# Rotary key turned in the first projections, no barrier between the two layers, first output products in the local stage, norm vector applied ahead of the root

### What is the reference?

```python
for l in range(DEPTH):                     # DEPTH = 2
    h = rms_norm(x, norm_pre[l]); mem_n = rms_norm(mem, mem_norm[l])
    y = even_layer(...) if l % 2 == 0 else odd_layer(...)
    x = x + rms_norm(y, norm_post[l])

def even_layer(...):
    c_q, c_kv, k_rope, g_mla, q_swa, k_swa, v_swa, g_swa, q_mem, g_mem = split(h @ w_in)
    o_mla = mla_attention(...) * silu(g_mla)       # 8 heads; q and kv from rms_norm(c_q), rms_norm(c_kv); keys end in rope(k_rope)
    o_swa = banded_attention(window=128, sinks, relative bias) * silu(g_swa)
    o_mem = memory_attention(q_mem, mem_n) * silu(g_mem)
    return concat(o_mla, o_swa, o_mem) @ w_out
# odd_layer: compressed, selected and window-512 attention, gated, and memory attention, then @ w_out
```

### Which lines change?

In `p0` the two square sums move behind the product of values and key, the transposes of the key behind them, and the projection of the local keys becomes the last job. VectorE turns the key at the end of its part of `p0`; GpSimd adds the causal mask to the bias and copies the turned key there. `mla` starts without these steps. The first pair of fillers in `swa` computes a second product of unsummed blocks directly after the first, and the sinks are written ahead of the sums. Eight products (four tiles, two halves) of the first output row are done as fillers near the end of `swa`, and their weights are loaded earlier. The semaphores of the two attention stages are cleared ahead of the output block, and the barrier between the layers goes. The products of the next stage that follow the last row of layer one are ordered anew. In the last row of the kernel the norm vector is multiplied in before the root is known, scaling and adding become one pass for each half, and each half has its own store.

```diff
+
+        def copies(bank):
+            nc.scalar.activation(q1, PS[:, bank, :], ACT.Copy, scale=scale)
+            return nc.scalar.activation(g1, PS[:, bank, :], ACT.Copy, scale=scale)
...
+        if direct_second:
+            steps[0].update(act=copies, act_us=1.3)
+            steps[4].update(dve=with_sums(plain(q1, q1), *after[0]))
+            steps[1].update(dve=with_sums(plain(g1, g1), *after[1]))
+            steps[2].update(dve=with_sums(plain(g0, g1), *after[2]))
+            steps[3].update(dve=with_sums(plain(q0, g0), *after[3]))
+            steps = [steps[n] for n in (0, 4, 1, 2, 3, 5, 6)]
...
+        nc.clear_and_free_semaphores(past_signals)
...
-                    for k in range(tiles):
+                    for k in range(0 if t else begun, tiles):
                         if t == 0:
                             pe.wait_ge(wo_in[k], 16 * len(row_runs(k)))
                         for c in range(2):
-                            ins = nc.tensor.matmul(PS[:, 2 * t + c, :], oT[:, k, t * P:(t + 1) * P], wo(k)[:, c * HALF:(c + 1) * HALF],
+                            ins = nc.tensor.matmul(PS[:, row_banks[t][c], :], oT[:, k, t * P:(t + 1) * P], wo(k)[:, c * HALF:(c + 1) * HALF],
...
-                tail(pe, 1)
+                pe.wait_ge(*emptied(18))
+                tail(pe, 0, range(KT))
+                pe.wait_ge(*emptied(19))
+                tail(pe, 1, range(0, 3))
                 transposes(QB - 1)
-                pe.wait_ge(*emptied(20))
-                tail(pe, 0)
+                tail(pe, 1, range(3, KT))
 
...
+                sp.wait_ge(high_done, 3)
+                sp.dma_start(out_dst[(QB - 1) * P:QB * P, hi], yt[:, (QB - 1) % 4, hi]).then_inc(out_done[(QB - 1) % 4], 16)
                 sp.wait_ge(res_done, QB)
-                sp.dma_start(out_dst[(QB - 1) * P:QB * P, :], yt[:, (QB - 1) % 4, :]).then_inc(out_done[(QB - 1) % 4], 16)
+                sp.dma_start(out_dst[(QB - 1) * P:QB * P, lo], yt[:, (QB - 1) % 4, lo]).then_inc(out_done[(QB - 1) % 4], 16)
                 for p in range(4):
...
                     dve.wait_ge(part_sq, p)
                     nc.vector.tensor_scalar(stat2[:, b:b + 1], stat2[:, b:b + 1], 1.0 / D, EPS, ALU.mult, ALU.add)
+                    nc.vector.tensor_tensor(y_b[:, hi], y_b[:, hi], g_w[:, hi], ALU.mult)
                     dve.drain()
                     add_product(6, y_b[:, lo], y_b[:, lo]).then_inc(summed, 1)
+                    dve.drain()
+                    nc.vector.tensor_tensor(sq_w[:, hi], y_b[:, lo], g_w[:, lo], ALU.mult)
                     dve.wait_ge(sq_done, b + 1)
                     nc.vector.scalar_tensor_tensor(out=stat[:, b:b + 1], in0=stat[:, b:b + 1], scalar=1.0 / D, in1=stat2[:, b:b + 1],
                                                    op0=ALU.mult, op1=ALU.add)
                     inverse(b)
-                    scale(y_b, y_b, b, slice(0, D))
-                    add_skip(b)
+                    dve.wait_ge(x_in[b % 2], 16 * (b // 2 + 1))
+                    for cut, src, done in ((hi, y_b[:, hi], high_done), (lo, sq_w[:, hi], res_done)):
+                        nc.vector.scalar_tensor_tensor(out=y_b[:, cut], in0=src, scalar=stat[:, b:b + 1], in1=xt[:, b % 2, cut],
+                                                       op0=ALU.mult, op1=ALU.add).then_inc(done, 1)
...
-    key_part = wsl_t[64:96, KT * P:2 * KT * P]
+    key_part = work[64:96, 7 * SEQ:8 * SEQ]
...
                     nc.vector.scalar_tensor_tensor(out=cqn[:, k, :], in0=cqn[:, k, :], scalar=gq[:, k:k + 1], in1=rs, op0=ALU.mult, op1=ALU.mult)
             else:
                 nc.vector.scalar_tensor_tensor(out=ckvn, in0=ckvn, scalar=gkv, in1=rs, op0=ALU.mult, op1=ALU.mult)
-        dve.drain()
+        dve.wait_ge(key_turned_out, 1)
+        rotary_key(dve)
...
         for h in range(HEADS):
             pool.dma_start(band[:, h * 256:(h + 1) * 256], skewed[:, h * SKEW:h * SKEW + 256]).then_inc(band_in, 16)
+        pool.wait_ge(band_in, 16 * HEADS)
+        own = band[:, :].rearrange("p (h n) -> p h n", h=HEADS)[:, :, P:256]
+        nc.gpsimd.tensor_tensor(own, own, causal.unsqueeze(1).to_broadcast([P, HEADS, P]), ALU.add)
+        pool.drain()
+        pool.wait_ge(key_ready, 1)
+        for hf in range(2):
+            nc.gpsimd.tensor_copy(kset[1][hf][64:96, :], kset[0][hf][64:96, :])
...
-    even_jobs.append((None, square_sums([0, 1]), root_out(rs_q, 256)))
-    even_jobs.append((None, square_sums([2]), root_out(rs_kv, 128)))
+    def key_out(act, ps):
+        nc.scalar.activation(flat2(kr), ps, ACT.Copy).then_inc(key_turned_out, 1)
+        return act.drain()
+
     even_jobs += [(None, distance_bias(h), distance_out(h)) for h in (0, 2, 4, 6)]
     even_jobs.append((lambda slot: [(vk_w[:, :, a:a + n], col_runs(we)[:, :, c:c + n])
                                     for a, c, n in ((0, E_VSWA, P), (P, E_KR, 32), (P + 32, E_KR + 16, 16), (P + 48, E_KR, 16))],
                       values_and_key, swv_out))
+    even_jobs.append((None, square_sums([0, 1]), root_out(rs_q, 256)))
+    even_jobs.append((None, square_sums([2]), root_out(rs_kv, 128)))
+    even_jobs.append((None, key_turned, key_out))
     even_jobs.append((cols(we, (0, E_KSWA, P)), "feat", copy_out(flat2(swk))))
-    even_jobs.append((None, key_turned, copy_out(flat2(kr))))
...
-    def keys_apart(pool):
-        pool.wait_ge(band_in, 16 * HEADS)
-        own = band[:, :].rearrange("p (h n) -> p h n", h=HEADS)[:, :, P:256]
-        nc.gpsimd.tensor_tensor(own, own, causal.unsqueeze(1).to_broadcast([P, HEADS, P]), ALU.add)
-        pool.drain()
-        pool.wait_ge(key_ready, 1)
-        for dst in kset[1]:
-            nc.gpsimd.tensor_tensor(dst[64:96, :], kr[64:96, :], key_part, ALU.add)
-        pool.drain().then_inc(key_part_read, 1)
...
-    attention_stage("mla", [mla_track], mla_plan, mla_jobs, {**mla_roles, "q_s": swa_roles["q_s"], "gate_s": swa_roles["gate_s"]},
+    mla_signals = attention_stage("mla", [mla_track], mla_plan, mla_jobs, {**mla_roles, "q_s": swa_roles["q_s"], "gate_s": swa_roles["gate_s"]},
                     dict(qkv=0, gate=0, q_s=0, gate_s=0), mbufs, lead=3, free_banks=mla_banks,
-                    start_roles=[("q_s", 0), ("gate_s", 0)], also_load=first_pair, setup_pool=keys_apart,
-                    setup_dve=rotary_key, setup_ready=key_ready)
+                    start_roles=[("q_s", 0), ("gate_s", 0)], also_load=first_pair)
...
+    def begun_job(c):
+        def emit(bank, m):
+            nc.tensor.wait_ge(even_out["wo_in"][m], 16 * len(even_rows(m)))
+            return nc.tensor.matmul(PS[:, bank, :], oT[:, m, 0:P], even_wo(m)[:, of_col(c)], start=m == 0, stop=False)
+        return dict(name="begun", role=None, i=0, c=c, mm=BEGUN, us=WIDE_US, emit=emit, end_by=swa_plan["steps"] - 3, not_before=0)
+
+    BEGUN, BEGUN_BANKS = 4, (3, 7)
+    p5_done, sums_done = swa_jobs.index(p5) + 1, len(swa_jobs)
+    swa_jobs += [begun_job(c) for c in range(2)]
+
     def swa_late(sp, bias_done, fill_done, done_n):
-        sp.wait_ge(fill_done, len(swa_jobs))
-        even_out["first"](sp)
+        sp.wait_ge(fill_done, p5_done)
+        even_out["send"](sp, range(BEGUN))
+        sp.wait_ge(fill_done, sums_done)
+        even_out["send"](sp, range(BEGUN, 7))
+
+    def swa_banks(s, job):
+        return [BEGUN_BANKS[job["c"]]] if job["name"] == "begun" else [7, 3]
     swa_stagings = [(None if i < 2 else unit_of(swa_plan, 0, 2 * i - 3, True), lambda i=i: swa_fill(i)) for i in range(PAIRS)]
...
-                          (right_slots[0:6], right_slots[6:12], right_slots[12:18]), (even_left_1, even_left_1, even_left_3), queue["first"], first_halves)
-    nc.clear_and_free_semaphores(layer_sems)
-    nc.all_engine_barrier()
-    layer_sems.clear()
+                          (right_slots[0:6], right_slots[6:12], right_slots[12:18]), (even_left_1, even_left_1, even_left_3), queue["first"], first_halves,
+                          BEGUN, BEGUN_BANKS, mla_signals + swa_signals)
```

More of the change, by code:

```diff
@@ L109, in sb @@
         return ctx.enter_context(nc.sbuf_tensor(name, [P, width], dt))
-    layer_sems = []
     def sem(name):
-        layer_sems.append(nc.alloc_semaphore(name))
-        return layer_sems[-1]
+        return nc.alloc_semaphore(name)
     def kept_sem(name):
@@ L634, in bank_free @@
                 return exped.get(n, math.inf) + SIGNAL_US
+            if not any(jobs[n].get(engine) for engine in ("act", "dve")):
+                return math.inf
             left = [ready.get((n, 0), math.inf) for ready, engine in ((act_ready, "act"), (dve_ready, "dve")) if jobs[n].get(engine)]
@@ L792, in block_sums, with block_jobs @@
                 lambda: nc_engine.tensor_tensor(a21, a11, a21, ALU.subtract), lambda: nc_engine.tensor_tensor(s4, a12, s2, ALU.subtract))
-    def block_jobs(name, i, first_job, lo_hi, sums, right, query, gate, scale, tmp, after):
+    def block_jobs(name, i, first_job, lo_hi, sums, right, query, gate, scale, tmp, after, direct_second):
```

(83 more changed lines are left out.)

### What did one profiled run look like?

One profiled execution on the slowest core, in us unless ns is written; L12 is line 12 of the kernel. 1 busy time (PEld: TensorE's weight loads), 2 busy tenths in 40 slices (PEclk: granted clock), 3 DMA queues, 4 the chain that ended last, 5 costly groups with the idle time before them and its releaser, 6 DMA issues. The chain is left out here.

```text
span 1597.1 us, 21581 instructions
## 1 busy us (share of the span) xinstructions
PE 1541.0 (96%) x7420; PEld 929.5 (58%) x7420; DVE 674.9 (42%) x1892; ACT 592.2 (37%) x1591; POOL 543.6 (34%) x509
## 2 busy tenths in 40 slices
PE   7999999999899999989999999999999999999997
PEld 6665565555455555544444488567667667667443
DVE  3453535443554444452443301235345345444634
ACT  5232445443433333322221212356456456456211
POOL 0012335344523332323000100456456456546400
PEclk9999999999999999999999999999999999999999
DMA  9411100100111111072111903110010010100322
GB/s 273 116 66 39 37 20 6 24 1 1 27 27 27 28 27 27 1 216 87 53 53 39 241 30 81 40 28 15 1 41 15 2 41 15 28 15 2 132 79 79
DMA packets 110581, 82.98 MB, mean 52 GB/s; under 512 B 51408, under 2 KB 99792, under 8 KB 110064
## 3 DMA queue, kind: packets, MB, share of 16 engines
q1 hardware_dynamic: 107776, 71.82, 16.4%
q0 software_dynamic: 2384, 9.08, 2.0%
q10 hardware_dynamic: 288, 0.49, 0.1%
HBM read 68.27 MB, written 11.01 MB: 50 GB/s over the span
## 5 line engine op out<-in xcount | busy, mean ns | idle before, releaser
L1081 POOL TENSOR_SCALAR work_odd<-work_odd 128x64 f32<-128x64 f32 (+8 forms) x224 | 260.0, 1174 | 200.0 <-DVE work_odd L1153 167.3
L1081 POOL TENSOR_SCALAR work<-work 128x256 f32<-128x256 f32 (+7 forms) x160 | 197.8, 1239 | 326.4 <-DVE work L1150 326.1
L776 PE MATMUL PS<-hT,w_slots 128*128 128x512 f32 x544 | 258.9, 594 | 4.1 <-DVE queries L2418 1.8
L1132 DVE CUSTOM_DVE_ANT_0 PS<-PS,work_odd 128x64 f32<-128x64 f32 (+4 forms) x192 | 105.3, 559 | 186.2 <-PE PS L980 176.4
L1042 ACT ACTIVATE work<-PS 128x256 f32<-128x256 f32 (+3 forms) x192 | 80.3, 432 | 248.4 <-PE PS L1008 248.0
L1042 ACT ACTIVATE work_odd<-PS 128x384 f32<-128x384 f32 (+3 forms) x228 | 99.5, 461 | 175.3 <-PE PS L1008 174.3
L980 PE MATMUL PS<-keys,queries 128*128 128x512 f32 (+4 forms) x512 | 138.7, 394 | 0.0
L1051 ACT ACTIVATE work_odd<-PS,work_odd 128x64 f32<-128x64 f32 (+8 forms) x224 | 123.5, 556 | 29.8 <-DVE work_odd L1132 27.9
L776 PEld LDWEIGHTS PS<-hT,w_slots 128*128 128x128 f32 x544 | 92.7, 191 | 65.1 <-issue 64.0
L980 PEld LDWEIGHTS PS<-keys,queries 128*128 128x128 f32 x512 | 84.1, 190 | 51.3 <-issue 39.1
L1051 ACT ACTIVATE work<-PS,work 128x257 f32<-128x257 f32 (+9 forms) x160 | 91.7, 573 | 52.4 <-DVE work L1141 28.3
(11 more groups left out here) (329 smaller groups left out, 2311.7 us busy)
## 6 DMA issues: line engine op xcount, KB each, us to landing
w_slots<-w_mem_kv SPq DMA_DIRECT2D x16, 512.0 KB, 4.4
w_slots<-w_in_odd SPq DMA_DIRECT2D x13, 512.0 KB, 4.0
w_slots<-w_in_even SPq DMA_DIRECT2D x12, 512.0 KB, 4.7
work<-x SPq DMA_DIRECT2D x8, 512.0 KB, 9.0
w_slots<-w_in_even SPq DMA_DIRECT2D x16, 256.0 KB, 4.3
work<-w_out_even SPq DMA_DIRECT2D x8, 512.0 KB, 5.6
work_odd<-x SPq DMA_DIRECT2D x8, 512.0 KB, 4.5
x_scratch<-work_odd SPq DMA_DIRECT2D x8, 512.0 KB, 2.9
```

Of the source, the lines that this page charges most:

```text
L776: return nc.tensor.matmul(PS[:, bank, :], w[:, m, :], hT[:, m, cut], start=m == 0, stop=m == KT - 1)
L1081: ins = nc.gpsimd.tensor_scalar(cut, cut, coef[:, p["col"]:p["col"] + 1], None, ALU.mult)
L1132: ins = nc.vector.tensor_tensor_reduce(out=lg, in0=lg, in1=u["tr"]["bias"](p), scale=1.0, scalar=3e38, op0=ALU.add, op1=ALU.min, accum_out=mn)
```

### How fast was the old version?

| what | value |
|---|---|
| median time | 1600.0 us |
| profiled execution: its own time, span | 1598.92 us, 1597.1 us |
| TensorE busy | 1541.0 us (96%), 7420 matmuls |
| VectorE, ScalarE, GpSimd busy | 674.9, 592.2, 543.6 us |
| granted TensorE clock | 0.996 |
| `p0` ends, `mla` starts | TensorE's last product ends at 142.5, first of `mla` at 143.89 us |
| `p0`: distance bias, values and key | 5.44 us from 99.75, 22.75 us from 105.13 |
| `mla`: turning the key (VectorE) | 1.22, 3.27, 2.35 us, from 143.89 |
| `swa` starts | 416.05 us; TensorE waits 0.87, 0.22, 0.43, 0.77 and 1.49 us up to 428.39 |
| output of layer one | first product at 701.85 us |
| last row of the output | scale 1.28 from 1591.36, add 1.22 from 1592.72, store issued at 1593.97 us |

### What happened to the run time?

Change in run time: +0.37%.

| | before | after |
|---|---|---|
| median time | 1599.72 us (8 runs, 1598.59 to 1602.82) | 1606.55 us (8 runs, 1604.39 to 1607.52) |
| ratio to before, 95% interval | | 1.0037 (1.0028 to 1.0047) |
| profiled execution, its span | 1598.92, 1597.1 us | 1605.72, 1603.9 us |
| TensorE busy | 1541.0 us | 1544.2 us |
| granted TensorE clock | 0.996 | 0.991 |

A forecast was written before the change was run, and what follows sets the result against it. The prediction took TensorE to bound the kernel, busy 1541.0 of 1597.1 us. It summed 1600.0 + 9.5 lost - 6.9 gained to about 1602.6, said 1602 us for possible overlap, range 1594 to 1609.

The forecast's parts named there:

- the named loss: End of the first projections: late square sums, then key turning and copies, make the block end near 155 us, 11.3 lost.
- The length of the block: First projections: the block ends near 155 us, with VectorE and GpSimd finishing after TensorE; 11.3 us lost.
- The first reciprocal: VectorE in the first projections: starts at about 128 us instead of 99.37, behind steps of 22.75 and 5.4 us.
- GpSimd's copies: End of the first projections: copying both halves of the turned key takes about 5 us, by the sums replaced (5.54).
- The end of TensorE's own work: First projections: TensorE's work ends near 143.5 us, while the block ends near 155.
- TensorE's clock after the wait: Behind the first projections: the forecast counted 11.3 us lost at the block's end and named no fall of the clock.
- The wait of 1.8 us before the first score product: Start of latent attention: this TensorE wait comes back as a gain of 1.8 us, making the net loss 9.5.
- the start of the local stage: TensorE idles 3.8 us in five pieces; a second product without sums and sinks set early give back 2.8 us.
- The first output products as fillers: End of the local stage: they add no work and fill about 2.5 us of the waits.
- The border of the layers: Between the layers: a wait of 1.9 us shrinks by 0.8.
- The last output stage: Last row: fused passes against a product ahead of the last sum give 0.4 us, with the shorter last store 0.8.

### Why was the prediction right in its main loss and short in its size?

Forecast were 1602 us, within 1594 to 1609, with chances of 0.46 for the same time, 0.32 for slower and 0.22 for faster. Measured were 1606.55 us against 1599.72, a ratio of 1.0037 (1.0028 to 1.0047): inside the range and on the side of the named loss, but 6.8 us slower where 2 were forecast.

**The main cause was named and is shown.** The square sums moved behind the 22.75 us product of values and key, so the norms of the latents (16.9 us on VectorE, 13.1 of them two reciprocals) start at 130.0 us instead of 99.4, and with the turning of the key and its copy behind them the block of first projections ends at 154.7 instead of 143.9 us, while TensorE waits 9.0 us. With the square sums alone put back early the changed kernel took 1594.79 instead of 1606.55 us. With the turning and its copy alone put back into latent attention it took 1597.2. With only the edits of the first projections made to the kernel before, the time rose from 1599.99 to 1613.01. So neither move costs much by itself; the two in a row do, as they outlast TensorE's own work by 8.6 us (154.3 against 145.7).

**The length of the block: 11.3 us forecast, 10.8 measured.** That the figure came so close is in part luck, as errors nearly cancelled. The first reciprocal was put at 128 us and came at 130.0: part of the distance bias products, which use 32 rows, ran at a granted clock of 0.50 (from 100 us on), and there were 0.55 us of waiting for ScalarE among them; together they took 8.0 us instead of 5.4. GpSimd's copies were put at 5 us by the sums that they replace and took 2.4. The end of TensorE's own work was put near 143.5 us; it was 142.5 in the kernel before and 145.7 in the changed one.

**One step that failed: TensorE's clock after the wait.** The sum took the work behind the new wait at its old price. The eight products there took 6.52 us instead of 3.67, at a granted clock of 0.50 and then 0.70. With needless products that kept TensorE busy through the wait, the clock stayed at 1.00, the eight took 3.67 us, and the kernel 1604.82 us. In two other kernels with the same wait, the kernel before with only the edits of the first projections and the changed one without the second direct product, the eight took 5.50 and 5.44 us, so the price is 1.8 to 2.8 us; the medians, 1606.55 and 1604.82, show 1.7. The Trainium skill, "TensorE: Matmul & The Clock Gate", section "What's actually happening", has the idle engine fall back to half its clock until it has been busy again; the trace agrees, with the 0.50 behind the 9.0 us wait.

**The wait of 1.8 us before the first score product was saved, as forecast,** but not by moving the turning alone. With the turning in latent attention, the mask sum of GpSimd not beside it and GpSimd's second key made by copies, there was no such wait. With the mask sum put beside it 0.98 us returned, and VectorE's product took 3.27 us instead of 1.22. The other 0.8 us lie where VectorE turns the queries: two products took 1.23 and 1.14 us beside the two sums by which GpSimd made the second key in the kernel before, 0.88 and 0.68 beside the copies that replace them. The change moves the mask sum and replaces these sums as well. The Trainium skill, "GPSIMD Engine Reference", section "1. Specifications", says that GpSimd shares its SBUF interfaces with VectorE and contends with VectorE instructions that have two SBUF inputs; the 3.27 us agree.

**The other step that failed, the start of the local stage: 2.8 us of gain forecast, none measured.** The waits of 3.8 us were taken for a lack of work that TensorE could do at once, and they are not that. The second score product, at which they end, waits for VectorE, whose row maximum starts 10.6 us after its first sum, in the kernel before (416.93 to 427.49 us) as in the changed one (428.08 to 438.65), and equally many fillers stand before the product in both orders. The second direct product only gathers the waits into one of 4.93 us, and the clock fell to 0.50 behind it. Without that product the second score product came at the same 12.48 us, the stage was 2.1 us shorter in the profiled execution, and the time the same (1606.63 us).

**The other gains were somewhat larger than forecast.** They are read from the timeline of the changed kernel; no run has one of them alone. The first output products as fillers gave 2.2 us net of this clock loss (2.5 forecast without it), and about 4 with it taken out; the output stage behind them lost 0.7, of which 0.4 was a wait for weights. The border of the layers gave 1.7 (0.8 forecast): the wait of 1.9 us became 0.3. The last output stage gave 1.2 (0.8). All parts outside the first projections together are worth 4.9 us by this timeline and 6.5 by the medians (1613.01 against 1606.55); the kernel of 1613.01 us lost 1.6 us in its profiled execution to a low clock at the start of its last stage, whose work these edits do not touch.

**The sum.** Forecast: 9.5 lost, 6.9 gained, +2.6, rounded to +2. Measured: at the first score product 11.7 us lost, then 4.9 gained, +6.8. In this profiled execution the missing 4.2 us are the 2.8 of the clock, the 2.8 that the start of the local stage did not give, and 1.4 on the other side in the smaller terms.

### What carries over to other kernels?

When a job is moved behind a long one, follow its whole chain on the other engines to the next point where all engines meet, and compare the chain's end with the end of TensorE's own work; two moves that are each free can together pass that point. Price a new long wait of TensorE with the products behind it, not with the wait alone (here 9.0 us of waiting cost 1.8 to 2.8 more), and do not expect that short waits gathered into one long one stay as cheap. A filler helps only if the awaited result does not come from an engine that the fillers do not relieve: look for the chain that ends last at that wait.

### What was not expected of the hardware?

- The granted clock fell to 0.50 behind waits of 9.0 and 4.93 us in this kernel. It stayed at 1.00 behind waits of 1.2 to 1.6 us at the first of these places and of 1.49 and 2.00 us at the second.
- It also fell while TensorE was busy without a pause, and not only through the change. In the kernel before it fell at the end of the distance bias products of 32 rows (99.75 to 105.19 us) and behind them; in the kernel after during them (stretch, length, TensorE busy, clock, DMA share, GB/s; the first two rows are of the kernel before):

```profile
104.00:106.00 2.00, 2.00 (x8) 0.90 0.00 0
106.00:110.00 4.00, 4.00 (x17) 0.62 0.70 295
...
100.00:102.00 2.00, 2.00 (x4) 0.50 0.00 0
102.00:104.00 2.00, 2.00 (x6) 0.50 0.00 0
```

- How long it stayed low there differed from kernel to kernel, with the same work: its mean between 92 and 130 us was 0.87 in three of those with late square sums and 0.91 in the other three. At the start of the last stage it fell in two of the eight timelines, and eight products took 5.31 and 5.17 us instead of 3.67. Differences of 1 to 2 us between single timelines can come from such falls alone. What makes the clock fall at these places no run shows.
- A reciprocal of 128x1024 float32 took 6.55 us on VectorE; the other instructions of this size took 0.7 to 1.3.
- VectorE's product of two tensors took 3.27 instead of 1.22 us while GpSimd added two tensors, and GpSimd's sum 3.35 instead of 2.35.
